# A decoder step on eight cores: two token blocks' memory projections, block by block or pass by pass

## The chip, the cores and the metric

One Trainium2 chip, all 8 cores, one program on each with its own share of the tokens and no exchange between them. The metric is the device time in microseconds of the slowest core. A change below 1 to 2% needs repeated runs to be seen.

## What is computed

One step of a two-layer decoder trunk in float32 for a prompt of 512 tokens and 8 samples of 4 tokens, D = 1024. Layer 0 mixes tokens by sliding-window attention (12 query heads, 4 key/value heads, sinks, QK norm, rotary), layer 1 by a short gated convolution. Beside the mixer, each layer has a 4-head cross-attention into 256 memory tokens, and after it an MLP of width 4096. The part that the change touches is the projection of the memory tokens to keys and values, which depends on no layer's output:

```python
def _mem_kv(mem, g, w_kv, k_g):
    n = mem.shape[0]
    kv = _rms_norm(mem, g) @ w_kv                 # 256 x 1024 times 1024 x 512, for each layer
    mk = kv[..., :X_DIM].reshape(n, N_MEM, N_X_HEADS, HEAD_DIM)
    mv = kv[..., X_DIM:].reshape(n, N_MEM, N_X_HEADS, HEAD_DIM)
    return _rms_norm(mk, k_g), mv
```

`trunk`, for a prompt and for samples: `x += concat(mixer(h), cross_attend(qx, mk, mv)) @ w_out`, then `x += relu(norm(x) @ w_up)**2 @ w_down`, with `h @ w_in` giving q, k, v and qx.

## The kernel before, in words

Each core handles 70 rows (64 own prompt tokens, 4 sample tokens, 2 halo tokens), 128 more halo tokens for keys and values, and all 256 memory tokens.

**Weights come as units.** All weights lie in 92 units of 128 x 2048 float32 (1 MB), in the order of use; a unit holds four slices of 128 x 512, numbered j = 0 to 3. Units 0 and 1 are keys and values, 2 to 5 the queries (two panels, q0 and q1), 6 and 7 layer 0's memory projection, 8 and 9 layer 1's, then the output projection, the MLP, the convolution layer. A unit is loaded into one of 12 stage buffers by the SP queue, which waits for `w_used` (units that TensorE is done with) when the buffers are taken. Each float32 product is made of three passes of fp32r matmuls, hi*hi, lo*hi and hi*lo of rows and weights. ScalarE makes a unit's high part (`split_hi`, `halves_hi`; 4 buffers), VectorE the low part in place of the staged unit (`split_lo`, `halves_lo`). Units 1, 4 and 5 are split in halves with semaphores of their own, the memory units in quarters, since each slice is multiplied by a gain on the way.

**Every engine runs a written order.** There is no planner. Each engine's program is a list of calls, executed in order; an engine that waits for a semaphore holds up all that stands behind it.

**Banks.** Panels write one PSUM bank of two (`acc`), in turn by their place in the list `PANELS`: kv, kvh, q0, q1, m0 block 0, m0 block 1, m1 block 0, m1 block 1, and so on. A bank is taken by `acc_take` (L387), which waits until ScalarE has read the panel two places before:

```python
i = PANELS.index(key)
if i >= 2:
    before = PANELS[i - 2]
    if before in ACT_READ:
        pe.wait_ge(acc_free, acc_read(before))
```

Transposes go to four other banks (`tp`), in the order of the list `TP`.

**The memory part.** `turn_mem` (L434) transposes the 256 x 1024 memory tokens in four groups of four; ScalarE copies each bank as the high part (`mem_hi`, L819), VectorE subtracts for the low part (`mem_lo`, L1130). TensorE calls `turn_mem` between units 2 and 3, inside panel q0 (L545). `memory(l)` (L468) returns 16 steps of three matmuls: (unit, slice j, block b), with j ahead of b, so that a step is one slice for one block of 128 tokens. Step (0, 0, b) takes block b's bank. For layer 0 the eight steps of unit 6 are called in the order 0, 2, 4, 6, 1, 3, 5, 7 (L549), that is all of block 0 and then all of block 1; those of unit 7 in order, after the transposes of the keys (kT). For layer 1 the 16 steps are spread between the pieces of the attention (L596 to L639), so that TensorE has work while ScalarE and VectorE do the softmax. When block 0 is whole, `m_whole` releases ScalarE's `read_memory(l, 0)`; `w_used` releases that of block 1.

**ScalarE's order around it** (L889 to L911): root for the halo keys; `mem_hi(0)`; `halves_hi(4)`; `mem_hi(1)`; `halves_hi(5)`; square and read of q0; `split_hi(6)`; square and read of q1; `split_hi(7)`; sums of squares of the memory tokens; root for the queries; copy of kT; `split_hi(8)`; `read_memory(0, 0)` and `(0, 1)`; copy of qT; `split_hi(9)`; copy of qx.

**VectorE's order** (L1195 to L1239): keys (norm, rotary); `halves_lo(4)`; `mem_lo(0)`; `halves_lo(5)`; `split_lo(6)`; `mem_lo(1)`; `split_lo(7)`; norm and rotary of the queries (`q_done`); units 8; the scores.

Of the kernel before, what the change touches and what calls it, by code (L numbers as in the profile page):

```python
# [24 lines left out]
T = OWN + ST + HALO  # L25
# [11 lines left out]
NW = 512  # L37
GROUPS = FF // NW
KU = 4
# [12 lines left out]
U_KV, U_Q, U_MEM = 0, 2, (6, 8)  # L52
# [4 lines left out]
NSTG, NHI = 12, 4  # L57
# [29 lines left out]
def build_kernel(nc, xm, xh, mem, wst, ca, cb, kcT, vc, xkT, xv, o_y, o_kv, o_kc, o_vc, o_m, o_cv):  # L87
# [13 lines left out]
    w_stage, w_lo = [], []  # L101
# [4 lines left out]
    w_hi = [place(f"w_hi{i}", [128, UNIT], f32r)[0] for i in range(NHI)]  # L106
# [76 lines left out]
    with ExitStack() as ctx:  # L183
# [49 lines left out]
        def mem_part(n, j):  # L233

            l = int(n >= U_MEM[1])
            return (KU - 1) * (2 * l + n - U_MEM[l]) + j + 1
# [49 lines left out]
        @block.sync  # L286
        def _(sp):
            def weights(n):

                if n >= NSTG:  # L290
                    sp.wait_ge(w_used, n - NSTG + 1)
                sp.dma_start(w_stage[n % NSTG][:, :], wst[n]).then_inc(w_in[n % NSTG], 16)

            sp.dma_start(x[0:T, :], xm).then_inc(ld["x"], 16)
            for j in range(2):
                w = slice(j * 2 * NW, (j + 1) * 2 * NW)
                sp.dma_start(w_stage[0][:, w], wst[0, :, w]).then_inc(w_in[0] if j else w_first, 16)
            sp.dma_start(xhalo[:, :], xh).then_inc(ld["xh"], 16)
            weights(1)
            weights(2)  # L300
            sp.dma_start(con_b[:, 0:B_FIRST], cb[:, 0:B_FIRST]).then_inc(ld["cb"], 16)
            weights(3)
            sp.dma_start(memx[:, :, :], mem).then_inc(ld["mem"], 16)
            weights(4)
            weights(5)
            sp.dma_start(con_b[:, B_FIRST:B_MSELF], cb[:, B_FIRST:B_MSELF]).then_inc(ld["cb_rest"], 16)
            for n in range(6, 8):
                weights(n)
            sp.wait_ge(tp_full, TP.index(("xh", 1)) + 1)
            sp.dma_start(kT[:, :, H + T:KEYS], kcT).then_inc(ld["kc"], 16)  # L310
            sp.dma_start(vcs[:, :], vc).then_inc(ld["vc"], 16)
            sp.dma_start(con_b[0:T, B_MSELF:B_N], cb[0:T, B_MSELF:B_N]).then_inc(ld["masks"], 16)
            weights(8)
            def cached_keys(l):
                sp.dma_start(mkT[:, :, NMEM:XKEYS], xkT[:, l]).then_inc(ld["xk"], 16)

            cached_keys(0)
            for n in range(9, NSTG):
                weights(n)

            sp.wait_ge(n_ssq, R_MEM + 2)
            sp.wait_ge(tp_full, TP.index(("mem", 3)) + 1)
            sp.dma_start(xvs[:, :, :, :], xv).then_inc(ld["xv"], 16)
            for n in range(NSTG, U_MEM[1] + 1 + NSTG):
                weights(n)

            sp.wait_ge(tp_full, TP.index(("sx0", 1)) + 1)
            cached_keys(1)
            for n in range(U_MEM[1] + 1 + NSTG, NU):
                weights(n)  # L330
            for i, (a, b) in enumerate(Y_PARTS):

                sp.wait_ge(x_add, 7 + i)
                sp.dma_start(o_y[:, a:b], x[0:T1, a:b]).then_inc(out_y, 16)
            sp.wait_ge(out_y, 16 * len(Y_PARTS))
            sp.wait_ge(out_a, 16 * 4)

        @block.tensor
        def _(pe):
# [47 lines left out]
            def acc_take(key):  # L387
# [6 lines that stand above are left out]
                    else:  # L394
                        pe.wait_ge(x_add, 4 * int(before[0][1]) + before[1] + 1)
                return acc[i % 2]
# [71 lines left out]
            def memory(l):  # L468

                outs = [acc_bank((f"m{l}", b)) for b in range(2)]  # L470

                def step(i, j, b):
                    if (i, j) == (0, 0):
                        acc_take((f"m{l}", b))
                    if (j, b) == (0, 0):
                        pe.wait_ge(m_lo, 2 * i + 2)
                    if b == 0:
                        pe.wait_ge(*((w_mem_lo, mem_part(U_MEM[l] + i, j)) if j + 1 < KU else (w_los, U_MEM[l] + i + 1)))
                    mm = half_unit(outs[b][:, :], U_MEM[l] + i, lambda k: mT_hi[:, k, b * 128:(b + 1) * 128],
                                   lambda k: mT_lo[:, k, b * 128:(b + 1) * 128], range(4 * i, 4 * i + 4), i == 0, i == 1, j, j + 1)  # L480
                    if (j, b) == (KU - 1, 1):
                        mm.then_inc(w_used, 1)
                    elif (i, j) == (1, KU - 1):
                        mm.then_inc(m_whole, 1)

                return [lambda i=i, j=j, b=b: step(i, j, b) for i in range(2) for j in range(KU) for b in range(2)]

            def turn_qx(l):
                bank = tp_take(f"qxT{l}", (qxT_out, l + 1))
# [52 lines left out]
                                       start=(t == 0), stop=(t == 1))  # L542
                mm.then_inc(pv, 1)

            panel("q0", U_Q, T, between=turn_mem)  # L545
            panel("q1", U_Q + 2, T)
            steps = memory(0)

            for n in (0, 2, 4, 6, 1, 3, 5, 7):  # L549
                steps[n]()  # L550

            pe.wait_ge(k_done, 2)
# [3 lines left out]
                mm = pe.transpose(bank[:, c * (H + T) + H:(c + 1) * (H + T)], z[0:T, 1024 + c * 128:1024 + (c + 1) * 128], ident[0:T, 0:T])  # L556
            mm.then_inc(tp_full, 1)

            for n in range(8, 16):
                steps[n]()  # L560
            def self_scores(i):

# [38 lines left out]
                mm = pe.transpose(bank[:, c * T:(c + 1) * T], z[0:T, c * 128:(c + 1) * 128], ident[0:T, 0:T])  # L601
            mm.then_inc(tp_full, 1)
            steps[0]()
            steps[1]()
            steps[2]()
            turn_qx(0)
            steps[3]()
            pe.wait_ge(kT_out, 1)
            pe.wait_ge(qT_out, 1)
            pe.wait_ge(ld["kc"], 16)  # L610
# [1 line left out]
            for i in range(0, NQH, 4):  # L612
                self_scores(i)
                self_scores(i + 2)
                if i == 4:
                    turn_mk(0)
                if i < 8:
                    steps[4 + i // 2]()
                    steps[5 + i // 2]()
            cross_scores(0)  # L620
            steps[8]()
            steps[9]()
            turn_p(0)
            steps[10]()
            turn_p(1)
            steps[11]()
            self_values(0)
            turn_p(2)
            steps[12]()
            self_values(1)  # L630
            turn_p(3)
            steps[13]()
            self_values(2)
            steps[14]()
            self_values(3)
            turn_px(0, 0)
            steps[15]()
            pe.wait_ge(ld["xv"], 16)
            turn_px(0, 1)  # L639

# [116 lines left out]
        def _(act):  # L757
# [131 lines left out]
            square_acc(s[:, 256:512], "kvh", H, R_HALO, U_KV + 2, 256)  # L889
            read_acc(z[:, 1536:2048], "kvh", H, R_HALO, U_KV + 2)  # L890
            root_heads("kh", H, 4)
            mem_hi(0)
            halves_hi(4)
            mem_hi(1)
            halves_hi(5)
            square_acc(q_sq[0:T, 0:512], "q0", T, R_MAIN, U_Q + 2, 512)
            read_acc(z[0:T, 0:512], "q0", T, R_MAIN, U_Q + 2)
            split_hi(6)
# [177 lines left out]
        def _(dve):  # L1076
# [121 lines left out]
            invert_heads("kh", H, 4)  # L1198
            keys("kh", H, 1536, 256, 2)
            halves_lo(4)  # L1200
            mem_lo(0)
            halves_lo(5)
            split_lo(6)
            mem_lo(1)
            split_lo(7)
# [448 lines left out]
```

## Time and profile before

| | us |
|---|---|
| three runs | 328.60, 343.51, 328.58 (median 328.60) |
| the profiled execution | 328.69 |
| its span, slowest core | 326.9 |
| spans of all cores | 325.3 to 326.9 |
| TensorE busy | 313.9 |
| VectorE busy | 264.3 |
| ScalarE busy | 251.4 |

The profile shows one execution, on its slowest core, core 1. Times are from the start of the span. In a timeline, a row is a start, a length, the engine, the line, the operation with its output and inputs, and how often it is repeated; in square brackets stands how long the engine was idle before it and who ended that. PE is TensorE, DVE VectorE, ACT ScalarE. A matmul's length holds the time in the pipeline: the next starts some 0.23 us after it, while its own length is 0.39. Most matmuls are recorded under L369 to L371, the three passes of a helper.

### The profile page before, as it was taken

How to read it: one execution, taken by the hardware profiler on the slowest of the kernel's cores; microseconds unless marked ns; L12 is line 12 of the kernel's file. 1: busy time of each engine (PE TensorE's matmuls, PEld its weight loads, DVE VectorE, ACT ScalarE, POOL GpSimd, SP SyncE). 2: the span in 40 equal slices, each digit the busy share in tenths (PEclk: the TensorE clock that was granted, in tenths of full speed). 3: DMA queues.
4: the chain of work that ended last, by engine and by line, in shares of the span. 5: the costliest groups of instructions: out<-in, count | busy, mean ns of one | idle time of the engine just before them, and what ended most of it. 6: DMA issues, size and time to landing. Idle time of an engine off the chain costs nothing.

```text
span 326.9 us, 4190 instructions; the slowest of 8 cores (325.3 to 326.9 us)
## 1 busy us (share of the span) xinstructions
PE 313.9 (96%) x1590; PEld 197.6 (60%) x1590; DVE 264.3 (81%) x271; ACT 251.4 (77%) x306; POOL 24.3 (7%) x39
## 2 busy tenths in 40 slices
PE   8798999999999999999999999899999999999995
PEld 3465687777656666666666555565566656656662
DVE  2569998886797879877978987899988987797782
ACT  2798889896788866966887698988878696679660
POOL 0030104411045000000000000000000000000000
PEclk9999999999999999999999999999999999999999
DMA  7999999999999999999999999999999999999101
GB/s 178 317 333 340 331 301 330 328 344 324 333 351 347 332 322 345 346 330 354 339 348 341 345 346 342 327 328 335 338 342 354 336 348 346 344 328 327 53 2 34
DMA packets 15891, 101.22 MB, mean 310 GB/s; under 512 B 1820, under 2 KB 3306, under 8 KB 4096
## 3 DMA queue, kind: packets, MB, share of 16 engines
q1 hardware_dynamic: 15456, 100.33, 91.4%
q0 software_dynamic: 272, 0.54, 0.4%
q8 instruction: 13, 0.21, 0.2%
q10 hardware_dynamic: 144, 0.09, 0.1%
q14 instruction: 6, 0.05, 0.0%
HBM read 100.14 MB, written 0.82 MB: 309 GB/s over the span
## 4 chain that ended last, share of the span: by engine, by line
PE 70%; DVE 14%; ACT 6%; DMA 6%; issue 2%; SPq 1%; DVEq 0%; ACTq 0%
PE acc L369 13%; PE acc L370 12%; PE acc L371 12%; PE dn L369 9%; PE dn L370 9%; PE dn L371 9%; DMA w_stage<-wst 6%; DVE w_lo L1091 5%; ACT w_hi L759 4%; DVE w_lo L1106 3%; PE tp L670 1%; PE tp L570 1%; DVE w_lo L1169 1%; ACT p_x L826 1%; DVE xT_lo L1117 1%
## 5 line engine op out<-in xcount | busy, mean ns | idle before, releaser
L1091 DVE TENSOR_TENSOR w_lo<-w_stage,w_hi 128x2048 fp32r<-128x2048 f32 x77 | 173.5, 2292 | 25.7 <-ACT w_hi L759 25.7
L759 ACT ACTIVATE w_hi<-w_stage 128x2048 fp32r<-128x2048 f32 (+2 forms) x94 | 165.7, 1799 | 7.5 <-PE acc L371 4.4
L369 PE MATMUL acc<-w_hi,xT_hi 128*70 128x512 f32 (+1 forms) x192 | 77.1, 401 | 5.0 <-DVE w_lo L1169 1.6
L370 PE MATMUL acc<-w_hi,xT_lo 128*70 128x512 f32 (+1 forms) x192 | 75.5, 393 | 0.0
L371 PE MATMUL acc<-w_lo,xT_hi 128*70 128x512 f32 (+1 forms) x192 | 75.5, 393 | 0.0
L369 PE MATMUL dn<-w_hi,uT_hi 128*70 128x512 f32 (+1 forms) x128 | 50.6, 396 | 0.0
L370 PE MATMUL dn<-w_hi,uT_lo 128*70 128x512 f32 (+1 forms) x128 | 50.4, 393 | 0.0
L371 PE MATMUL dn<-w_lo,uT_hi 128*70 128x512 f32 (+1 forms) x128 | 50.3, 393 | 0.0
L369 PEld LDWEIGHTS acc<-w_hi,xT_hi 128*70 128x70 f32 (+1 forms) x192 | 26.7, 139 | 24.1 <-issue 5.9
L371 PEld LDWEIGHTS acc<-w_lo,xT_hi 128*70 128x70 f32 (+1 forms) x192 | 26.7, 139 | 17.8
L370 PEld LDWEIGHTS acc<-w_hi,xT_lo 128*70 128x70 f32 (+1 forms) x192 | 26.7, 139 | 14.6
L759 ACT ACTIVATE uT_hi<-tp 128x280 fp32r<-128x280 f32 (+1 forms) x16 | 6.5, 404 | 34.4 <-PE tp L670 34.4
L371 PEld LDWEIGHTS dn<-w_lo,uT_hi 128*70 128x70 f32 (+1 forms) x128 | 17.8, 139 | 12.0
L370 PEld LDWEIGHTS dn<-w_hi,uT_lo 128*70 128x70 f32 (+1 forms) x128 | 17.8, 139 | 11.5
L369 PEld LDWEIGHTS dn<-w_hi,uT_hi 128*70 128x70 f32 (+1 forms) x128 | 17.7, 139 | 11.6
L1106 DVE TENSOR_TENSOR w_lo<-w_stage,w_hi 128x1024 fp32r<-128x1024 f32 x14 | 16.9, 1215 | 1.2 <-ACT w_hi L759 1.2
L369 PE MATMUL acc<-w_hi,mT_hi 128*128 128x512 f32 x32 | 13.6, 425 | 0.0
L369 PE MATMUL acc<-w_hi,oT_hi 128*70 128x512 f32 (+1 forms) x32 | 12.8, 399 | 0.4 <-DVE oT_lo L1289 0.4
L371 PE MATMUL acc<-w_lo,oT_hi 128*70 128x512 f32 (+1 forms) x32 | 12.6, 393 | 0.0
L370 PE MATMUL acc<-w_hi,oT_lo 128*70 128x512 f32 (+1 forms) x32 | 12.6, 393 | 0.0
L371 PE MATMUL acc<-w_lo,mT_hi 128*128 128x512 f32 x32 | 12.6, 392 | 0.0
L370 PE MATMUL acc<-w_hi,mT_lo 128*128 128x512 f32 x32 | 12.6, 392 | 0.0
(161 smaller groups left out, 333.6 us busy)
## 6 DMA issues: line engine op xcount, KB each, us to landing
w_stage<-wst SPq DMA_DIRECT2D x91, 1024.0 KB, 16.4
w_stage<-wst SPq DMA_DIRECT2D x2, 512.0 KB, 7.4
memx<-mem SPq DMA_DIRECT2D x1, 1024.0 KB, 19.9
xhalo<-xh SPq DMA_DIRECT2D x1, 512.0 KB, 9.7
mkT<-xkT SPq DMA_DIRECT2D x2, 256.0 KB, 19.8
xvs<-xv SPq DMA_DIRECT2D x1, 512.0 KB, 10.6
x<-xm SPq DMA_DIRECT2D x1, 280.0 KB
con_b<-cb SPq DMA_DIRECT2D x1, 192.0 KB, 14.5
```

Source lines behind the costliest of these rows:

```text
L369: pe.matmul(out, a_hi, w_hi[sh][:, w], start=(first and j == 0), stop=False)
L370: pe.matmul(out, a_lo, w_hi[sh][:, w], start=False, stop=False)
L371: mm = pe.matmul(out, a_hi, w_lo[sl][:, w], start=False, stop=(last and j == KU - 1))
L570: mm = pe.matmul(banks[p][0:T, a:b], qT[r, int(part > 0), c, :], kT[r, kv // 2, k:k + b - a], start=(part == 0), stop=(part == 2))
L670: mm = pe.transpose(bank[:, c * rows:(c + 1) * rows], u_act[0:rows, g % 2, c * 128:(c + 1) * 128], ident[0:rows, 0:rows])
L759: return act.activation(out, in_, ACT.Copy, **kw)
L826: return act.activation(dst, src, ACT.Exp, bias=smx[0:T, 0, stat:stat + 1], scale=-1.0, accum_out=smx[0:T, 1, stat:stat + 1])
L1091: ins = dve.tensor_tensor(w_lo[n % NSTG][:, :], w_stage[n % NSTG][:, :], w_hi[n % NHI][:, :].bitcast(f32), ALU.subtract)
L1106: ins = dve.tensor_tensor(w_lo[n % NSTG][:, w], w_stage[n % NSTG][:, w], w_hi[n % NHI][:, w].bitcast(f32), ALU.subtract)
L1117: dve.tensor_tensor(dst, src, hi.bitcast(f32), ALU.subtract).then_inc(n_lo, 1)
L1169: dve.tensor_tensor(w_lo[n][:, w], w_stage[n][:, w], w_hi[n % NHI][:, w].bitcast(f32), ALU.subtract).then_inc(w_los if j else w_half_lo, 1)
```

## The change

Six edits: the transfer of the memory tokens is issued after unit 4 and not before it; `turn_mem` is called between units 4 and 5 (in panel q1) and not between units 2 and 3; a step of `memory` is now one slice for both blocks, six matmuls that go to the two banks in turn within each pass, and the first step takes both banks; the 16 steps become 8, and their calls between the attention's pieces are regrouped; in ScalarE's order each half of the memory tokens' copies comes after a halved unit (`halves_hi(4)`, `mem_hi(0)`, `halves_hi(5)`, `mem_hi(1)`); in VectorE's order `mem_lo(0)` comes after `halves_lo(5)`.

```diff
@@ sync
             weights(3)
+            weights(4)
             sp.dma_start(memx[:, :, :], mem).then_inc(ld["mem"], 16)
-            weights(4)
             weights(5)
@@ tensor, memory(l)
-                def step(i, j, b):
-                    if (i, j) == (0, 0):
-                        acc_take((f"m{l}", b))
-                    if (j, b) == (0, 0):
+                def step(i, j):
+                    n = U_MEM[l] + i
+                    k, w = 4 * i + j, slice(j * NW, (j + 1) * NW)
+                    first, last = (i, j) == (0, 0), (i, j) == (1, KU - 1)
+                    if first:
+                        for b in range(2):
+                            acc_take((f"m{l}", b))
+                    if j == 0:
                         pe.wait_ge(m_lo, 2 * i + 2)
-                    if b == 0:
-                        pe.wait_ge(*((w_mem_lo, mem_part(U_MEM[l] + i, j)) if j + 1 < KU else (w_los, U_MEM[l] + i + 1)))
-                    mm = half_unit(outs[b][:, :], U_MEM[l] + i, lambda k: mT_hi[:, k, b * 128:(b + 1) * 128],
-                                   lambda k: mT_lo[:, k, b * 128:(b + 1) * 128], range(4 * i, 4 * i + 4), i == 0, i == 1, j, j + 1)
-                    if (j, b) == (KU - 1, 1):
+                    pe.wait_ge(*((w_mem_lo, mem_part(n, j)) if j + 1 < KU else (w_los, n + 1)))
+                    for part, (rows, weights) in enumerate(((mT_hi, w_hi[n % NHI]), (mT_lo, w_hi[n % NHI]), (mT_hi, w_lo[n % NSTG]))):
+                        for b in range(2):
+                            mm = pe.matmul(outs[b][:, :], rows[:, k, b * 128:(b + 1) * 128], weights[:, w],
+                                           start=(first and part == 0), stop=(last and part == 2))
+                            if last and (part, b) == (2, 0):
+                                mm.then_inc(m_whole, 1)
+                    if j == KU - 1:
                         mm.then_inc(w_used, 1)
-                    elif (i, j) == (1, KU - 1):
-                        mm.then_inc(m_whole, 1)
-                return [lambda i=i, j=j, b=b: step(i, j, b) for i in range(2) for j in range(KU) for b in range(2)]
+                return [lambda i=i, j=j: step(i, j) for i in range(2) for j in range(KU)]
@@ tensor, order of the calls
-            panel("q0", U_Q, T, between=turn_mem)
-            panel("q1", U_Q + 2, T)
+            panel("q0", U_Q, T)
+            panel("q1", U_Q + 2, T, between=turn_mem)
             steps = memory(0)
-            for n in (0, 2, 4, 6, 1, 3, 5, 7):
+            for n in range(4):
                 steps[n]()
...
-            for n in range(8, 16):
+            for n in range(4, 8):
                 steps[n]()
...
             steps[0]()
+            turn_qx(0)
             steps[1]()
-            steps[2]()
-            turn_qx(0)
-            steps[3]()
...
                 if i < 8:
-                    steps[4 + i // 2]()
-                    steps[5 + i // 2]()
+                    steps[2 + i // 4]()
             cross_scores(0)
-            steps[8]()
-            steps[9]()
+            steps[4]()
             turn_p(0)
-            steps[10]()
             turn_p(1)
-            steps[11]()
+            steps[5]()
             self_values(0)
             turn_p(2)
-            steps[12]()
+            steps[6]()
             self_values(1)
             turn_p(3)
-            steps[13]()
             self_values(2)
-            steps[14]()
+            steps[7]()
             self_values(3)
             turn_px(0, 0)
-            steps[15]()
             pe.wait_ge(ld["xv"], 16)
             turn_px(0, 1)
@@ scalar
+            halves_hi(4)
             mem_hi(0)
-            halves_hi(4)
+            halves_hi(5)
             mem_hi(1)
-            halves_hi(5)
             square_acc(q_sq[0:T, 0:512], "q0", T, R_MAIN, U_Q + 2, 512)
@@ vector
             halves_lo(4)
+            halves_lo(5)
             mem_lo(0)
-            halves_lo(5)
             split_lo(6)
```

## Rows read from the trace of the kernel before

**Rows 1.** The page: the span, and TensorE's, VectorE's and ScalarE's busy time.
```profile
span 326.9 us, 4190 instructions; the slowest of 8 cores (325.3 to 326.9 us)
PE 313.9 (96%) x1590; PEld 197.6 (60%) x1590; DVE 264.3 (81%) x271; ACT 251.4 (77%) x306; POOL 24.3 (7%) x39
```

**Rows 2.** Waits, whole span: engine, line, whom for, us in total, times, longest.
```profile
ACT w_hi L759 <- DMA w_stage<-wst: 3.2, 4, 1.2
...
SPq L292 <- PE acc L371: 151.9, 49, 12.3
```

**Rows 3.** Timeline of TensorE, 26 to 51 us.
```profile
26.39 1.91 PE L441 MATMUL tp<-con_a,memx 128*128 128x128 f32 x16
...
32.27 0.42 PE L369 MATMUL acc<-w_hi,xT_hi 128*70 128x512 f32 x1 [1.20 <-DVE w_lo L1169]
...
35.65 0.45 PE L369 MATMUL acc<-w_hi,xT_hi 128*70 128x512 f32 x1 [0.42 <-DVE w_lo L1169]
...
38.49 0.40 PE L369 MATMUL acc<-w_hi,mT_hi 128*128 128x512 f32 x1
...
43.98 0.27 PE L555 MATMUL tp<-con_a,z 128*128 128x128 f32 x1
...
44.29 0.48 PE L369 MATMUL acc<-w_hi,mT_hi 128*128 128x512 f32 x1
...
49.87 0.54 PE L601 MATMUL tp<-con_a,z 70*128 70x70 f32 x6
50.33 0.47 PE L369 MATMUL acc<-w_hi,mT_hi 128*128 128x512 f32 x1
```

**Rows 4.** Timeline of ScalarE, 30 to 51 us.
```profile
30.49 1.08 ACT L759 ACTIVATE mT_hi<-tp 128x512 fp32r<-128x512 f32 x2
31.45 2.02 ACT L759 ACTIVATE w_hi<-w_stage 128x1024 fp32r<-128x1024 f32 x2
...
33.93 0.67 ACT L759 ACTIVATE z<-acc,rstd 70x512 f32<-70x512 f32 x1
...
38.69 0.69 ACT L811 ACTIVATE q_sq<-acc,rstd 70x512 f32<-70x512 f32 x1 [1.31 <-PE acc L371]
...
39.85 2.56 ACT L759 ACTIVATE w_hi<-w_stage,con_a 128x512 fp32r<-128x512 f32 x4
...
49.39 1.37 ACT L759 ACTIVATE zm<-acc,rstd 128x512 f32<-128x512 f32 x2 [1.32 <-PE acc L371]
```

**Rows 5.** Timeline of VectorE, 30 to 50 us.
```profile
30.91 2.35 DVE L1169 TENSOR_TENSOR w_lo<-w_stage,w_hi 128x1024 fp32r<-128x1024 f32 x2
...
34.37 2.35 DVE L1169 TENSOR_TENSOR w_lo<-w_stage,w_hi 128x1024 fp32r<-128x1024 f32 x2
36.64 2.73 DVE L1096 SCALAR_TENSOR_TENSOR w_lo<-w_stage,con_a,w_hi 128x512 fp32r<-128x512 f32 x4
...
48.57 0.96 DVE L1225 TENSOR_TENSOR z<-z,q_sq 70x768 f32<-70x768 f32 x1
```

**Rows 6.** Timeline of TensorE at the start: matmuls on zeros, before any weight is there.
```profile
5.74 2.76 PE L425 MATMUL dn<-still 128*128 128x512 bf16 x12
```

**Rows 7.** Timelines of TensorE and VectorE in the attention, 60 to 77 us.
```profile
70.06 0.55 PE L590 MATMUL dn<-pT,z 128*64 128x198 f32 x2 [0.25 <-ACT pT L759]
...
76.29 0.41 PE L530 MATMUL tp<-con_a,p_x 70*128 70x70 f32 x4
...
60.85 0.42 DVE L1246 CUSTOM_DVE_ANT_0 p_s<-tp,con_b,nsink 70x198 f32<-70x198 f32 x1 [0.54 <-PE tp L570]
```

**Rows 8.** Windows, core 1, then core 3: busy time by engine, granted clock, DMA share, GB/s.
```profile
28.00:36.00 8.00, 6.38 (x29) 3.54 (x28) 7.79 (x16) 7.80 (x12) 0.48 (x2) 1.00 0.98 327
...
322.00:323.00 1.00, 0.44 (x2) 0.00 (x0) 0.53 (x2) 0.00 (x0) 0.00 (x0) 1.00 0.22 84
...
325.00:327.00 2.00, 0.00 (x0) 0.00 (x0) 0.00 (x0) 0.00 (x0) 0.00 (x0) 0.50 0.04 15
```

**Rows 9.** Windows, core 1, in the first MLP.
```profile
120.00:160.00 40.00, 40.00 (x183) 24.35 (x182) 32.70 (x19) 32.33 (x26) 0.00 (x0) 1.00 1.00 340
```

## The prediction

> **What bounds the kernel now.** I read the page's totals first: TensorE is busy for 313.9 of 326.9 us, more than any other engine [rows 1]. Next the waits: ScalarE waits for weight transfers only 4 times, 3.2 us in all, while the queue that issues them waits 151.9 us in 49 pieces for TensorE to free a buffer [rows 2]. So transfers wait for TensorE and not the reverse, and a microsecond that TensorE loses early is not found again later in the transfers. What is left to read is where TensorE stands still around the edit, and that is read from the timelines of the three engines between 26 and 52 us [rows 3 to 5].
>
> There the order is: unit 4 (first half of panel q1) starts at 32.27 after 1.20 us of waiting for VectorE's low part; unit 5 starts at 35.65 after 0.42 us for the same reason; then the memory projections run without a gap, 38.49 to 43.98, transposes of kT, 44.29 to 49.87 [rows 3]. VectorE takes unit 4 at 30.91 (2.35 for its two halves) and unit 5 at 34.37; in the 1.2 us between stand two subtractions for the memory tokens [rows 5]. The transposes of the memory tokens (26.39, 1.91 us for 16) [rows 3] stand inside panel q0, long before anybody needs them.
>
> **The change part by part.**
>
> *Unit 4 ahead of the memory tokens in the transfers.* Unit 5, issued behind both, is being split at 31.45 without a wait [rows 4], and VectorE takes unit 4 only at 30.91 [rows 5], since it had the keys to do before. Unit 4 coming some 3 us sooner and the tokens later changes nothing, as neither is late: 0. The number of transfers is the same.
>
> *The transposes move from q0 to q1, and ScalarE's order.* This is the first term. Before, ScalarE copied the tokens' first two banks ahead of unit 4. Now the transposes stand behind all of unit 4, and ScalarE's copy of the first two banks still stands ahead of its split of unit 5. ScalarE is in order, so unit 5 waits for TensorE to finish unit 4:
> - unit 4 still starts at 32.27, as VectorE sets that [rows 3, 5]. Its 12 matmuls take 2.8 us, as unit 5's (35.65 to 38.49 is 2.84); the transposes start at 35.1;
> - the first bank is full after a quarter of 1.91 us and the release, about 0.6: 35.7;
> - ScalarE copies two banks (0.96 from 30.49 to 31.45): 36.65; the first half of unit 5 takes half of 2.02, with its tail 1.06: 37.7 [rows 4];
> - VectorE's half takes half of 2.35, with its tail 1.22: 38.95 [rows 5]. TensorE starts unit 5 at about 39.05, against 35.65: **3.4 us late**.
>
> What was to be gained is small: VectorE's two subtractions no longer stand ahead of unit 5, but they covered only 0.42 us of waiting. The transposes themselves (1.7 us) lie in this wait.
>
> *Both banks at once.* This is the second term. The banks of the memory outputs are those of q0 and q1, and one is taken only when ScalarE has read its last content. Before, the first four steps write only q0's bank, and q1's is asked for at 38.49 + 4 x 0.69 = 41.2, when ScalarE had read it (squares from 38.69, read 0.67 from 39.3, done at 40.0). Now the first pass needs both. Unit 5 lasts 2.84 us (35.65 to 38.49) [rows 3], so q1 is whole at 42.1. ScalarE, from 36.65 on: split of unit 5 1.9 (31.45 to its end, less the tail), copies of the other two banks 0.96, square and read of q0 1.25 (0.69 and 0.67 less tails), split of unit 6 2.5, square and read of q1 1.25, the last with its tail [rows 4]: 38.55, 39.5, 40.75, 43.25, 44.5. So TensorE starts the memory projections at about 44.55, against 38.49: **6.05 us late**, the 3.4 among it. Is VectorE later still? From 38.95 it has the other half of unit 5 (1.1) and two memory subtractions (1.2): 41.25. Unit 6, which ScalarE begins at 40.75 and hands over in quarters of 0.65, follows at 41.5, and its first quarter (2.73 / 4) is there at 42.2 [rows 5]. It is not.
>
> The two memory units and kT take 11.38 us (38.49 to 49.87) as before, so TensorE comes to the transposes of q at 55.95. VectorE's queries are ready 12.9 us after it begins unit 6 (36.64 to 48.57 and 0.96) [rows 5], so at 54.4: no wait is added. Two queues also come later: SP, which waits for ScalarE's sums over the tokens (after the split of unit 7, so some 4.5 us late) before it issues units 12 and on, and GpSimd, which squares layer 0's keys after both reads. The first has room, as ScalarE hardly waits for transfers [rows 2], and the second's result is wanted only at the layer's memory keys, after the first scores: 0 for both.
>
> *The same in layer 1.* Its first step now needs both layer 0 outputs read. Before, ScalarE starts the first read at 49.39, 0.48 ahead of TensorE's end, and the two take 1.37; only the first is waited for, and TensorE goes on at 50.33 without a gap [rows 3, 4]. Now the first block's last matmul comes two matmuls nearer to the end (0.46): reads from 55.93 to 57.3, first step at 57.4, against 50.33: **7.05 us late**.
>
> *The alternation itself.* 96 matmuls before and after; each still loads its own rows. In the trace, 24 of them with a bank change at most once take 5.49 us (38.49 to 43.98), and 24 with a change after every third 5.58 (44.29 to 49.87) [rows 3]: 0.01 us for a change at most, some 70 more changes, +0.9 us. On the other side, 12 dummy matmuls of the same width, without accumulation, take 2.76 us with about 0.25 of tail, 0.21 each [rows 6]; if alternating reached that, 96 x 0.015 = -1.4 us. I take 0, the nearer row. The Trainium skill, "TensorE: Matmul & The Clock Gate", section "A second HAM failure mode: psum-queue depth-cycling", reports a kernel whose cycling through banks left such idles that the clock went up and down. By it this part would cost more; the row with the changes does not show it.
>
> *Half as many steps between the attention's pieces.* The same matmuls are regrouped. One wait goes: TensorE stood 0.25 us before the second value product (70.06) [rows 7], and the second half-step now fills it; and one half-step goes ahead of the last transposes of p_x (76.29), which come so much sooner. The fillers moved away from between the transposes of p uncover nothing, since the sums and copies they wait for are ready by a half-step. Between 0.25 and 0.7; I take **-0.4 us**.
>
> *Does the delay reach the end?* From the scores on, VectorE and ScalarE wait for TensorE's scores and TensorE then for them, so all three go with the latest. After 80 us TensorE is nearly continuous. The delay stays: 7.05 - 0.4 = 6.65. The profiled execution took 328.69 us (span 326.9 and 1.8 around it), which is also the median of the runs, 328.6. **Forecast: 335.3 us**, 2.0% slower.
>
> **The rivals.**
>
> *A clock drop.* In the new order TensorE stands idle three times for 2.3 to 2.5 us: from the end of unit 3 (29.8, as the transposes no longer delay it) to 32.27, after the transposes to 39.05, and from 42.1 to 44.55. All of 28 to 36 us was granted the full clock before, with 1.20 us as the longest wait; on core 3 TensorE has 0.44 us of work in 322 to 323 and none after, and the clock granted from 325 on is 0.50, the lower of 1.2 and 2.4 GHz [rows 8]. So the clock falls once the engine has stood still, and I ask what that costs here. Unit 5's 12 matmuls at 0.46 in place of 0.23 take 2.8 us more, of which ScalarE's split of unit 6 covers 1.2: +1.6, **336.9 us**. Against it: transposes stand in the longest stretch, and work follows each. The Trainium skill, same page, "HAM oscillation — how this bites in real kernels", says that waits between bursts put the engine back to the low clock, so that each burst starts cold. By that rule it comes out here; the full clock through the shorter waits neither shows nor excludes it.
>
> *Part of it is taken up in the attention.* VectorE's queries come 4.9 us late, TensorE's first step of layer 1 7.05. If the softmax and not the scores sets the pace there, the last term (1.0) goes: **334.3 us**. For it: TensorE waits for a copy at 70.06. Against it: at 60.85 VectorE has waited 0.54 us for TensorE's scores [rows 7].
>
> *Alternating is faster*, by the 1.4 us above: **333.9 us**.
>
> *Not slower.* If transfers set the pace later on, they swallow the delay. From 120 to 160 us they move 340 GB/s with all engines busy [rows 9], so a unit (1.049 MB) takes 3.08 us, and TensorE, with 12 matmuls of 0.23 and a few transposes, some 2.85: the lead shrinks by 0.2 us a unit, some 7 us in the 32 units of an MLP. It decides whether the lead ends within an MLP: then TensorE waits there whatever came before, and only the regrouping shows, **328.3 us**. Against it: such waits would be ScalarE's for transfers, 3.2 us in all [rows 2].
>
> **How the numbers follow.** Forecast 0.53 (334.5 to 336.2), clock 0.20, part taken up 0.15, alternation 0.08, not slower 0.04. The range 332.5 to 338.0 leaves out the last and the far end of the clock case, where memory matmuls are slowed too; its lower end is alternation and take-up together, 332.9, and a little. A 2% difference, about what a measurement can tell, is 335.2 us, in the middle of the likeliest case: of it a little over half is above, and nearly all of the clock case. Slower 0.50, same 0.48, faster 0.02.
>
> **What would show it.** Right: unit 5 starting near 39 us with VectorE idle about 4 us before it; the transposes of memory tokens near 35; a gap of about 2.5 us before the first memory matmul, which follows ScalarE's read of q1; the transposes of q near 56, the first step of layer 1 right after the second read of layer 0; and then the same distances as before to the end. Wrong: memory matmuls less than 4 us late, a pitch under 0.22 us in them, a granted clock under 1 between 36 and 48 us, or the distance from scores to the output projection shorter by more than 1 us.

## The result, and the profile after

338.5 us (median of 338.49, 338.11, 338.45 and 338.82) against 328.6: 1.030 times the time before, 95% interval 1.0281 to 1.0313. The change makes the kernel slower by 9.85 us. The forecast was 335.3, its range ended at 338.0; direction and place were right, 3.2 us are missing.

The page, of core 7, one of the three slowest cores (rows of before: [rows 1]), with the granted clock in tenths in 40 slices of 8.4 us:

```profile
span 336.4 us, 4192 instructions; the slowest of 8 cores (333.7 to 336.4 us)
...
PE 317.4 (94%) x1590; PEld 199.7 (59%) x1590; DVE 263.6 (78%) x271; ACT 250.7 (75%) x306; POOL 24.0 (7%) x39
...
PEclk9999879999999999999999999999999999999999
```

The same 1590 matmuls take 3.5 us more of TensorE's time (317.4 for 313.9), and the clock is under 0.9 in two slices, 34 to 50 us. Neither is in the forecast's sum. TensorE's timeline on core 6, another of the three; it answers to [rows 3]:

```profile
31.57 0.67 PE L369 MATMUL acc<-w_hi,xT_hi 128*70 128x512 f32 x1 [2.13 <-DVE w_lo L1167]
32.04 0.63 PE L370 MATMUL acc<-w_hi,xT_lo 128*70 128x512 f32 x1
32.47 0.63 PE L371 MATMUL acc<-w_lo,xT_hi 128*70 128x512 f32 x1
...
35.69 0.39 PE L371 MATMUL acc<-w_lo,xT_hi 128*70 128x512 f32 x1
35.92 1.91 PE L441 MATMUL tp<-con_a,memx 128*128 128x128 f32 x16
39.90 0.45 PE L369 MATMUL acc<-w_hi,xT_hi 128*70 128x512 f32 x1 [2.07 <-DVE w_lo L1167]
...
45.33 1.19 PE L484 MATMUL acc<-w_hi,mT_hi 128*128 128x512 f32 x2 [2.44 <-ACT z L757]
46.32 1.06 PE L484 MATMUL acc<-w_hi,mT_lo 128*128 128x512 f32 x2
47.17 1.06 PE L484 MATMUL acc<-w_lo,mT_hi 128*128 128x512 f32 x2
...
58.33 0.54 PE L606 MATMUL tp<-con_a,z 70*128 70x70 f32 x6
59.66 0.70 PE L484 MATMUL acc<-w_hi,mT_hi 128*128 128x512 f32 x2 [0.80 <-ACT zm L757]
...
85.92 0.42 PE L543 MATMUL dn<-pxT,zm 128*64 128x66 f32 x4 [0.39 <-DVE pxT L1294]
...
87.67 0.45 PE L369 MATMUL acc<-w_hi,oT_hi 128*70 128x512 f32 x1
```

Three of the waits in brackets are the ones that were summed, and what released them is too: 2.07 us for VectorE's half of unit 5, 2.44 for ScalarE's read of q1 (`z`), 0.80 for ScalarE's read of layer 0's second block (`zm`). What the sum left out stands in the starts: matmuls of unit 4 follow each other at 0.43 us (32.04 to 32.47) and not at 0.23 (35.69 to 35.92), and the first memory pairs at 0.99 and 0.85 (45.33, 46.32, 47.17) and not at 0.46. That is the low clock. Windows of core 6, and below them core 2 in the same execution (start:end, length, busy time of TensorE, its loads, VectorE, ScalarE, GpSimd; granted clock, DMA share, GB/s); of before, [rows 8]:

```profile
30.00:32.00 2.00, 0.43 (x1) 0.31 (x2) 2.00 (x3) 0.00 (x0) 0.48 (x2) 0.88 1.03 364
32.00:34.00 2.00, 2.00 (x6) 1.17 (x5) 0.56 (x1) 0.00 (x0) 0.00 (x0) 0.50 0.96 315
34.00:36.00 2.00, 2.00 (x8) 1.10 (x7) 0.00 (x0) 0.00 (x0) 0.00 (x0) 0.77 0.97 343
...
44.00:46.00 2.00, 0.67 (x2) 0.60 (x3) 2.00 (x4) 2.00 (x5) 0.00 (x0) 0.79 1.02 348
46.00:48.00 2.00, 2.00 (x6) 1.57 (x5) 2.00 (x4) 2.00 (x4) 0.00 (x0) 0.50 0.97 172
48.00:50.00 2.00, 2.00 (x9) 1.61 (x8) 2.00 (x4) 1.97 (x6) 0.00 (x0) 0.85 1.00 311
...
28.00:36.00 8.00, 5.82 (x33) 3.82 (x31) 4.05 (x9) 1.94 (x4) 0.48 (x2) 1.00 0.97 328
36.00:44.00 8.00, 3.57 (x15) 2.09 (x16) 7.17 (x10) 8.00 (x14) 0.85 (x1) 1.00 1.00 335
44.00:50.00 6.00, 6.00 (x21) 4.77 (x20) 5.81 (x12) 4.55 (x10) 0.00 (x0) 0.72 1.02 273
```

0.50 is 1.2 of 2.4 GHz. On core 6 it is granted twice, each time in work that begins after more than 2 us without a matmul (2.13 and 2.44); behind the third such wait, 2.07 ahead of unit 5, all eight cores keep 1.00. Cores 0, 1, 3, 6 and 7 have both falls and spans of 336.0 to 336.4; cores 2, 4 and 5 keep the full clock through unit 4, and their spans are 334.5, 334.9 and 333.7, 1.9 us less at the median, in the same execution. So core 2 shows the first two waits without a fall:

```profile
31.24 0.42 PE L369 MATMUL acc<-w_hi,xT_hi 128*70 128x512 f32 x1 [2.12 <-DVE w_lo L1167]
...
38.01 0.45 PE L369 MATMUL acc<-w_hi,xT_hi 128*70 128x512 f32 x1 [2.07 <-DVE w_lo L1167]
...
43.44 0.71 PE L484 MATMUL acc<-w_hi,mT_hi 128*128 128x512 f32 x2 [2.42 <-ACT z L757]
```

From the start of unit 4 to that of unit 5 it takes 6.77 us, against 3.38 before: 3.39 later, and 3.4 was forecast. From the start of unit 4 to the first memory matmul it takes 12.20, against 6.22 before (32.27 to 38.49 in [rows 3]): 5.98 later, and 6.05 was forecast. Core 6 takes 13.76.

ScalarE's and VectorE's timelines on core 6 (of before, [rows 4] and [rows 5]):

```profile
36.56 1.09 ACT L757 ACTIVATE mT_hi<-tp 128x512 fp32r<-128x512 f32 x2 [7.63 <-PE tp L441]
37.53 2.00 ACT L757 ACTIVATE w_hi<-w_stage 128x1024 fp32r<-128x1024 f32 x2
39.42 1.09 ACT L757 ACTIVATE mT_hi<-tp 128x512 fp32r<-128x512 f32 x2
40.38 0.69 ACT L809 ACTIVATE q_sq<-acc,rstd 70x512 f32<-70x512 f32 x1
40.95 0.70 ACT L757 ACTIVATE z<-acc,rstd 70x512 f32<-70x512 f32 x1
41.52 2.56 ACT L757 ACTIVATE w_hi<-w_stage,con_a 128x512 fp32r<-128x512 f32 x4
43.97 0.69 ACT L809 ACTIVATE q_sq<-acc,rstd 70x512 f32<-70x512 f32 x1
44.54 0.70 ACT L757 ACTIVATE z<-acc,rstd 70x512 f32<-70x512 f32 x1
```

```profile
30.21 2.35 DVE L1167 TENSOR_TENSOR w_lo<-w_stage,w_hi 128x1024 fp32r<-128x1024 f32 x2
38.62 2.36 DVE L1167 TENSOR_TENSOR w_lo<-w_stage,w_hi 128x1024 fp32r<-128x1024 f32 x2 [6.06 <-ACT w_hi L757]
```

ScalarE stands idle for 7.63 us, from 28.93, since its next instruction is the copy of transposes that TensorE does only behind unit 4. Unit 5 is staged for most of that time: where its split was put first (in the last experiment below) it began at 30.88. VectorE then waits 6.06 us for ScalarE. After that ScalarE works without a gap, in the very order that the forecast added up, to the read of q1, which ends with 45.24. Transfers are no part of it: ScalarE waits for them 3.1 us in 3 pieces, about as before [rows 2].

The experiments ran on three other chips, on each of which one die was slower than the other, in the kernel before too; they are compared by the spans of the cores of the better die, as the median over all executions, beside the kernel before on that same die.

### The profile page after: what moved, and what is told of

Same layout as the page of the kernel before. It is cut to its first block, busy times and chain, and to the rows that moved or that the text cites. A ratio compares the mean times of both kernels' runs of the same rounds, so it can differ in the third digit from the quotient of the medians.

```text
span 336.4 us, 4192 instructions; the slowest of 8 cores (333.7 to 336.4 us)
## 1 busy us (share of the span) xinstructions
PE 317.4 (94%) x1590; PEld 199.7 (59%) x1590; DVE 263.6 (78%) x271; ACT 250.7 (75%) x306; POOL 24.0 (7%) x39
## 4 chain that ended last, share of the span: by engine, by line
PE 71%; DVE 13%; ACT 8%; DMA 4%; issue 3%; SPq 0%; DVEq 0%; ACTq 0%
PE acc L369 10%; PE acc L371 10%; PE acc L370 10%; PE dn L369 9%; PE dn L370 9%; PE dn L371 9%; PE acc L484 7%; DVE w_lo L1089 5%; ACT w_hi L757 4%; DMA w_stage<-wst 4%; DVE w_lo L1104 3%; PE tp L668 1%; PE tp L523 1%; PE tp L575 1%; ACT z L757 1%
## 5 line engine op out<-in xcount | busy, mean ns | idle before, releaser
L1104 DVE TENSOR_TENSOR w_lo<-w_stage,w_hi 128x1024 fp32r<-128x1024 f32 x14 | 16.9, 1215 | 1.2 <-ACT w_hi L757 1.2
L484 PE MATMUL acc<-w_hi,mT_hi 128*128 128x512 f32 x32 | 11.3, 435 | 3.2 <-ACT z L757 2.4
L1167 DVE TENSOR_TENSOR w_lo<-w_stage,w_hi 128x1024 fp32r<-128x1024 f32 x6 | 7.1, 1220 | 7.5 <-ACT w_hi L757 7.5
L1350 DVE TENSOR_TENSOR uT_lo<-tp,uT_hi 128x280 fp32r<-128x280 f32 (+1 forms) x16 | 7.1, 444 | 6.8 <-ACT uT_hi L757 6.6
```

What stands on the lines that cost most here:

```text
L484: mm = pe.matmul(outs[b][:, :], rows[:, k, b * 128:(b + 1) * 128], weights[:, w], start=(first and part == 0), stop=(last and part == 2))
L1104: ins = dve.tensor_tensor(w_lo[n % NSTG][:, w], w_stage[n % NSTG][:, w], w_hi[n % NHI][:, w].bitcast(f32), ALU.subtract)
L1167: dve.tensor_tensor(w_lo[n][:, w], w_stage[n][:, w], w_hi[n % NHI][:, w].bitcast(f32), ALU.subtract).then_inc(w_los if j else w_half_lo, 1)
L1350: dve.tensor_tensor(uT_lo[:, g % 2, :, 0:rows], src, hi.bitcast(f32), ALU.subtract).then_inc(u_lo, 1)
```

## The experiments

Theory: the forecast's three waits, and two falls of the clock that they bring about, 1.5 to 1.9 us each. Rival: the waits alone are longer than worked out, or the alternation itself costs time, and the clock is a symptom of little price.

**Alternation alone**: the kernel before with the new steps and their new places; transfers, transposes, ScalarE and VectorE stay.

```diff
-                def step(i, j, b):
...
+                def step(i, j):
...
+                    for part, (rows, weights) in enumerate(...):
+                        for b in range(2):
```

> The kernel before with the new memory steps and their new places in the attention, and nothing else moved: transfers, transposes, ScalarE's and VectorE's orders as before. My theory (both banks are asked for at once): the first memory matmul waits for ScalarE's read of q1, which ended near 39.95 us, so it starts near 40.0 in place of 38.5 (1.5 late); the first step of layer 1 waits for the second read as well, 1.0 more; the regrouping gives 0.4 back: about 330.7 us, clock 1.00 throughout, since no wait is longer than 1.5 us. Rival, all of the loss is from the moved transposes: 328.2 to 328.6. Rival, going from bank to bank makes each matmul slower: a pitch above 0.23 us in these matmuls, and over 331.5 us.

Measured: 334.51 against 334.38; on the better die 328.8 against 326.8 (28 spans of before): +2.0, where +2.1 was expected. TensorE on core 0:

```profile
39.34 0.70 PE L484 MATMUL acc<-w_hi,mT_hi 128*128 128x512 f32 x2 [1.40 <-ACT z L757]
...
52.10 0.70 PE L484 MATMUL acc<-w_hi,mT_hi 128*128 128x512 f32 x2 [0.80 <-ACT zm L757]
```

Two waits for banks, 1.40 and 0.80; between them the two units and kT take 11.42 us (39.34 to 50.76), against 11.38 before [rows 3]. A change of bank after every matmul costs nothing, and gains nothing. These two short waits bring no fall: the clock is 1.00 from 28 to 50 on that core.

**The move alone**: the changed kernel with the old steps.

```diff
-                def step(i, j):
+                def step(i, j, b):
...
-            for n in range(4):
+            for n in (0, 2, 4, 6, 1, 3, 5, 7):
```

> The changed kernel with the memory steps of before (block 0, then block 1, three matmuls a step, old places); transfers, transposes, ScalarE's and VectorE's orders as changed. My theory: unit 5 still waits for ScalarE's copies, which wait for unit 4 (3.4 us), the clock falls once, in unit 4, after the 2.3 us of waiting ahead of it (1.55 more on the slow cores); q1's read is no longer waited for, and the first memory matmul follows unit 6's low part at 5.3 to 5.4 us late; the queries, which VectorE finishes about 6 us late, then hold TensorE a little: about 334.9 us, one stretch at the lower clock and not two. Rival, the banks are the whole loss: 329 us. Rival, the falls of the clock come with any move: two stretches at the lower clock, 336.5 us.

Measured: 339.02 against 334.38; better die 331.7 against 326.8, +4.9, where +6.3 was expected. TensorE on core 0:

```profile
31.49 0.42 PE L369 MATMUL acc<-w_hi,xT_hi 128*70 128x512 f32 x1 [2.09 <-DVE w_lo L1169]
...
38.26 0.45 PE L369 MATMUL acc<-w_hi,xT_hi 128*70 128x512 f32 x1 [2.07 <-DVE w_lo L1169]
...
41.55 0.48 PE L369 MATMUL acc<-w_hi,mT_hi 128*128 128x512 f32 x1 [0.30 <-DVE w_lo L1096]
```

Unit 5 starts 6.77 us after unit 4, 3.39 later than before: the forecast's 3.4 for this wait. The memory matmuls start 10.06 us after unit 4, for 6.22 before, so 3.84 later, with 0.30 us of waiting for VectorE behind unit 5. The expectation had 5.3 to 5.4 and a fall on the slow cores. Of this die's cores in that execution, core 1 had the low clock in unit 4 and core 2 in unit 5 (0.50 in 32 to 34 and in 40 to 42), cores 0 and 3 had no fall there.

**Half of the cause put right**: the changed kernel, but ScalarE splits unit 5 before it copies the tokens.

```diff
             halves_hi(4)
-            mem_hi(0)
             halves_hi(5)
+            mem_hi(0)
             mem_hi(1)
```

> The changed kernel, with ScalarE's split of unit 5 ahead of its first two copies of the memory tokens and nothing else changed. My theory: unit 5 is ready when TensorE comes from the transposes, so unit 5 starts with no wait, 2.3 us sooner; but ScalarE reaches the read of q1 only some 1.9 us sooner, since copies, q0 and unit 6 now stand behind the transposes; the first memory matmul waits longer, and the clock still falls twice (ahead of unit 4, and ahead of the memory matmuls): about 336.5 us. Rival, the order on ScalarE is the whole first term: 335.1 us or less. Rival, the second bank is the only thing that counts: 338.4.

Measured: 340.27 against 334.38 in time, better die 332.9 against 326.8, +6.1. TensorE on core 1:

```profile
30.50 0.42 PE L369 MATMUL acc<-w_hi,xT_hi 128*70 128x512 f32 x1 [2.07 <-DVE w_lo L1167]
...
40.81 1.19 PE L484 MATMUL acc<-w_hi,mT_hi 128*128 128x512 f32 x2 [2.82 <-ACT z L757]
```

From unit 4 to the first memory matmul it needs 10.31 us, 1.9 less than core 2 of the changed kernel. So the order of ScalarE gives back the 1.9 that was expected, and not the 3.4 of the rival. The span alone does not tell the two apart: +7.9 was expected, with two falls, and the rival said +6.5 or less. The wait ahead of the memory matmuls is longer (2.82 us), and the clock falls there on all four cores of the die, but in unit 4 on core 0 alone (0.52 in 34 to 36).

**Waits filled**: the changed kernel with matmuls on zeros, into a bank that nobody reads, in its three long waits.

```diff
+            def keep_busy(n):
+                for _ in range(n):
+                    pe.matmul(dn[0][:, 0:384], still2[:, 0:128], still2[:, :], start=True, stop=True)
...
+            keep_busy(12)                 # ahead of unit 4
+            ...                           # 12 behind turn_mem, 14 ahead of memory(0)
```

> The changed kernel, with matmuls on zeros into a free bank in TensorE's three long waits: 12 ahead of unit 4, 12 after the transposes, 14 ahead of the memory matmuls, each 0.16 us wide. They add work that is thrown away and take away no wait. My theory (forecast plus two falls of the clock): the granted clock stays 1.00 from 28 to 50 us on all cores, unit 4 and the first memory matmuls run at 0.23 us, and the time is what the forecast gave without a fall, 335.3 us, perhaps 0.3 more where the zeros overrun a wait. Rival, the low clock costs nothing because other engines are late anyway: 338.4 us with the clock at 1.00. Rival, matmuls on zeros don't hold the clock: 338.4 us with the same two low stretches.

Measured: 341.51 against 334.38; better die 333.65 against 326.75: +6.9, where the forecast without a fall says 6.65. Windows of its core 3:

```profile
28.00:36.00 8.00, 7.77 (x46) 5.08 (x45) 4.10 (x9) 1.88 (x4) 0.48 (x2) 1.00 0.96 321
36.00:44.00 8.00, 7.75 (x41) 4.30 (x39) 7.05 (x10) 8.00 (x14) 0.85 (x1) 1.00 1.01 331
44.00:50.00 6.00, 6.00 (x31) 4.91 (x30) 5.81 (x11) 5.01 (x12) 0.00 (x0) 1.00 1.01 294
```

With TensorE occupied the clock is 1.00 throughout, though the other engines are as late: unit 4 starts at 31.29 and the memory matmuls at 43.56, 12.27 us for the 12.20 of core 2 above. What is left is the forecast's sum. The changed kernel without zeros did not run on this chip, so what its falls cost is read from cores with and without one, above and below, and not from the difference of 6.9 and 9.85.

**Without the bank wait in layer 0**: alternation alone, with unit 6 block by block again and layer 1's first slice block by block.

```diff
+                    if (l, i) == (0, 0):
+                        ...               # block b: its bank, then its four slices
+                    elif (i, j) == (0, 0):
+                        for b in range(2):
+                            acc_take((f"m{l}", b))
+                            passes(i, j, (b,))
```

> The kernel before, with the pass-by-pass steps and their new places in the attention, but without either wait for a bank: unit 6 block 0 first and then block 1 (as before), and the first slice of layer 1 block by block; all other slices pass by pass. Transfers, transposes and the other engines' orders as before. My theory (alternating costs nothing, only asking for both banks at once does): the first memory matmul near 38.5 us, the first step of layer 1 without a wait, the regrouping's 0.4 us back: 328.2 us, 0.4 us under the kernel before. Rival, the alternation or the regrouping itself costs: 329 us or more, as part of the 2.0 us of the run with alternation alone.

Measured on another chip: 353.43 against 354.02; better die 326.85 against 326.25, +0.6, where -0.4 was expected: a miss. TensorE on core 6:

```profile
49.38 0.50 PE L481 MATMUL acc<-w_hi,mT_hi 128*128 128x512 f32 x1 [0.17 <-ACT zm L771]
51.46 0.31 PE L512 MATMUL tp<-con_a,z 70*128 70x70 f32 x2 [0.42 <-DVE z L1250]
61.42 1.95 PE L537 MATMUL tp<-mkT,qxT 64*70 64x256 f32 x16 [0.27 <-DVE soft_stats L1258]
76.25 0.42 PE L557 MATMUL dn<-pxT,zm 128*64 128x66 f32 x4 [0.38 <-DVE pxT L1308]
78.00 0.45 PE L369 MATMUL acc<-w_hi,oT_hi 128*70 128x512 f32 x1
```

Of the bank waits only 0.17 us is left, and the regrouping now shows its own price. The wait of 0.27 is in the kernel before as well; those of 0.42 (the cross queries are wanted half a step sooner than VectorE has them) and 0.38 (no half step is left between the transposes of p_x and the values that need them) are new, and one of 0.25 went [rows 7]. That is +0.55, and the stretch from the first layer 1 step to the output projection, 28.62 us for 28.08, is longer by 0.54.

**The same with VectorE taking unit 5 ahead of the tokens**, as the change orders it.

```diff
             halves_lo(4)
+            halves_lo(5)
             mem_lo(0)
-            halves_lo(5)
```

> As the kernel without a bank wait, and VectorE's order as changed (unit 5 ahead of the first two memory subtractions). My theory: the 0.4 us wait ahead of unit 5 goes and nothing takes its place, as unit 6 is not ready later; of it some 0.2 to 0.4 us is left at the queries, which VectorE finishes when it did: 327.8 to 328.0 us, the best so far. Rival: the queries hold TensorE as soon as it comes earlier, 328.2 us, the same as without this edit.

Measured: 353.13 against 354.02; better die 326.9, the same as without it, as the rival said; a gain of 0.2 to 0.4 was expected. The wait of 0.42 ahead of unit 5 is gone, but VectorE's queries are no sooner, and on core 6 layer 1's first step and the cross queries now wait 0.16 and 0.57 us for it. This part of the change is worth nothing.

**Only the first wait filled**: 12 matmuls on zeros ahead of unit 4.

```diff
+            keep_busy(12)
             panel("q1", U_Q + 2, T, between=turn_mem)
```

> The changed kernel with 12 matmuls on zeros ahead of unit 4 only. Theory, each fall costs some 1.5 us by itself: no fall in unit 4, one fall in the first memory matmuls; spans of an undisturbed die near 334.7 us, against 336.2 for cores with two falls and 333.5 for none. Rival, the fall in unit 4 is covered by other engines: spans stay near 336.2.

Measured: 359.94 against 354.02; better die 334.25 against 326.25, +8.0. Core 6:

```profile
31.05 0.42 PE L370 MATMUL acc<-w_hi,xT_hi 128*70 128x512 f32 x1 [0.15 <-DVE w_lo L1179]
...
33.85 1.91 PE L447 MATMUL tp<-con_a,memx 128*128 128x128 f32 x16
37.83 0.64 PE L370 MATMUL acc<-w_hi,xT_hi 128*70 128x512 f32 x1 [2.07 <-DVE w_lo L1179]
38.26 0.63 PE L371 MATMUL acc<-w_hi,xT_lo 128*70 128x512 f32 x1
...
43.77 0.70 PE L490 MATMUL acc<-w_hi,mT_hi 128*128 128x512 f32 x2 [1.40 <-ACT z L768]
```

One fall is left on each core of this die: on cores 5, 6 and 7 in unit 5 (36 to 42: 0.72, 0.72 and 0.79), behind the transposes and 2.07 us of waiting, and on core 4 in the memory matmuls. That the zeros moved it is not shown: the changed kernel without zeros, in the last experiment, has falls in unit 5 too. A fall in unit 5 is partly paid by the wait that follows, 1.40 instead of 2.42: from unit 5 to the first memory matmul core 6 takes 5.94 us (37.83 to 43.77) and core 4, which has no fall there, 5.42 (37.87 to 43.29). That fall costs 0.52.

**Only the last wait filled**: 14 such matmuls ahead of the memory projections.

```diff
             panel("q1", U_Q + 2, T, between=turn_mem)
+            keep_busy(14)
```

> The changed kernel with 14 matmuls on zeros ahead of the memory matmuls only. Theory, each fall costs some 1.5 us by itself: a fall in unit 4 on most cores, none in the memory matmuls; spans of an undisturbed die near 334.7 us, and 333.5 on cores where unit 4 escapes too. Rival, only the fall in the memory matmuls counts: all spans near 333.5.

Measured: 359.98 against 354.02; better die 334.45 against 326.25, +8.2. Here the four cores of one execution separate: core 5, with no fall anywhere, has a span of 332.1; cores 6 and 7, with the low clock in unit 4 (0.79 and 0.81 in 28 to 36), 334.4 and 335.0; core 4, with none there but 0.71 in 12 to 16, 334.5. Unit 4 takes 4.37 us on core 6 (31.14 to 35.51) and 2.79 on core 5 (30.63 to 33.42): one fall is 1.58 of the 2.3 between their spans, and 0.51 is the later start. And without one, the memory units and kT take 11.43 us (42.83 to 54.26 on core 5).

**The changed kernel again, beside both remedies at once**: on a third chip the changed kernel as it is, and with unit 5 split first, 12 matmuls on zeros ahead of unit 4 and 17 ahead of the memory projections.

```diff
             halves_hi(4)
-            mem_hi(0)
             halves_hi(5)
+            mem_hi(0)
             mem_hi(1)
...
+            keep_busy(12)
             panel("q1", U_Q + 2, T, between=turn_mem)
+            keep_busy(17)
```

> The changed kernel itself, as the measure for the next run on the same chip. Every theory: 338.5 us on an undisturbed chip; on an undisturbed die spans near 336 us for cores with two stretches at the lower clock, 334 to 335 with one, and no span under 333.5 unless a core has none.

> The changed kernel with ScalarE's split of unit 5 ahead of its copies of the tokens, and matmuls on zeros in the two long waits that are left (12 ahead of unit 4, 17 ahead of the memory matmuls). It gives the first term by itself, without a fall of the clock. My theory: of the 3.4 us ahead of unit 5 only 1.9 come back, as ScalarE's read of q1 is only that much sooner: spans of an undisturbed die near 331.7 us (333.6 with zeros in all waits, less 1.9), 333.8 us in time. Rival, the 3.4 us come back whole: spans near 330.2. Rival, q1's read holds the start in any order: 333.6.

Measured: 346.4 and 341.26, against 336.98 before; on the better die 336.1 and 333.8 against 328.7, +7.4 and +5.1. In the profiled executions that die has 335.0 to 336.5 and 332.2 to 332.7. The changed kernel's four cores show one fall each there (0.72 in 36 to 42 on cores 4 and 6, or 0.79 in 42 to 50 on cores 5 and 7), the other kernel's none (1.00 in both stretches), and from unit 4 to the first memory matmul core 5 takes 12.36 us and 10.47: 1.9 less, as expected of the order. That is most of the 2.3 us between the two medians; the rest, 0.4, would be the falls, two of which lie in unit 5, where they cost least. Both remedies together still leave a kernel slower than before, and on the better die no version of this family beat it.

## Why the prediction was right or wrong

*The step that failed is the clock.* The prediction summed 6.65 us with every matmul at full speed and set a fall aside as a rival: one, at unit 5, +1.6 us, 336.9, with a chance of 0.20, since "transposes stand in the longest stretch, and work follows each". The runs showed two falls, in unit 4 and in the first memory matmuls. Unit 4 takes 4.35 us (31.57 to 35.92) in place of 2.79 on core 2; the memory units and kT take 13.00 (45.33 to 58.33) in place of 11.43 at full clock: +1.56 and +1.57. The changed kernel shows the sign that the prediction itself had named, a clock under 1 between 36 and 48 us (0.50 in 46 to 48). The rival's 1.6 is near these two sizes by luck: it put all 12 matmuls of unit 5 at 0.46, 2.8 us more, and let ScalarE cover 1.2. In unit 4 only the first eight run at the low clock (starts 31.57 to 34.60) and nothing covers them, and a fall in unit 5 itself cost 0.52. So the rival had number, place and working wrong on this chip, and the falls belonged into the sum. The reason given against it does not hold: with the first wait filled, and in the changed kernel on the last chip, falls came right behind the transposes. The waits that the forecast itself had worked out, 2.3 to 2.5 us, were twice the longest that the rows of before had shown to be harmless (1.20, [rows 3, 8]), so the rows spoke for the rival more than the chance allowed. That the time is outside the range follows from it: the range left out "the far end of the clock case, where memory matmuls are slowed too", and that is what came.

The Trainium skill, "TensorE: Matmul & The Clock Gate", section "HAM oscillation — how this bites in real kernels", tells of a kernel whose bursts of matmuls each start cold after a wait for transfers, which it gives as some 3 to 5 us. The trace agrees in kind, at shorter waits: 0.50 behind 2.13 and 2.44 us, and 1.00 in the same places once they were filled; but also 1.00 behind 2.07 on all eight cores.

*The transposes and ScalarE's order*, forecast 3.4: right; 3.39 on core 2 and 3.39 with the move alone. Undoing ScalarE's order gave 1.9 back, twice.

*Both banks at once*, forecast 2.65, together 6.05: right; 2.59 and 5.98 on core 2. With the banks alone the wait is 1.40, as the read of q1 is then not delayed.

*Layer 1*, forecast 1.0: 0.87 (58.33 to 59.66 is 1.33, before 0.46). The take-up rival did not come: VectorE had the queries at 54.78, 3.55 us before TensorE's transposes of them, and the 0.87 stood.

*Alternation*, taken as 0: right; 11.42 us for 11.38, and the rival in which it is faster is out. The Trainium skill, same page, "A second HAM failure mode: psum-queue depth-cycling", tells of a kernel whose cycling through banks made the clock swing. Here 11.42 us with a change of bank at every matmul and the clock at 1.00 do not show it.

*The regrouping*, forecast -0.4: wrong in size, and in sign when it stands alone. In the changed kernel the stretch from the first layer 1 step to the output projection is 28.01 us for 28.08, -0.07; of the two new waits only that for `pxT` is left there, 0.39, as the late first step gives VectorE time for the cross queries. Alone it is +0.54. "The fillers moved away from between the transposes of p uncover nothing" held; the half step that stood ahead of the cross values did cover something.

*The delay reaches the end*: right. The sum on core 6 from unit 4 on is 7.54 to the first memory matmul (13.76 less 6.22: 5.98 and one fall), 1.62 (13.00 less 11.38, the other fall), 0.87 and -0.07: 9.96, against a span that is 9.5 longer than core 1's before, with a unit 4 that starts 0.70 sooner, and a median that is 9.85 higher. These are different cores, and 0.2 us of the span is not accounted for. *Not slower*, by transfers that swallow the delay, did not come: ScalarE's waits for them did not change.

## What to carry to other kernels

Moving work behind other work on one engine moves it on every in-order engine that touches it next: before a move, ask of each consumer's queue what stands behind the instruction that will now wait, here a staged and ready unit. A step that takes two buffers at once waits for the later one, so pairing two blocks in one step is bought with the time between their two releases. And where a forecast opens several waits on TensorE that are longer than any the profile shows as harmless, falls of the clock belong in the sum, as a term with a size and a chance, and not among the rivals alone: here they came behind two of three such waits on the slowest cores.

## What the runs showed of the hardware that was not expected

Waits of 2.1 to 2.4 us without a matmul were followed by 0.50, the low level of 1.2 GHz: in the profiled execution on five of eight cores in unit 4, and on all eight in the memory matmuls. Three cores had the same wait ahead of unit 4 (2.12 us on core 2, 2.09 on core 4, 2.23 on core 5, against 2.13 on core 6) and kept the full clock there: the same program has this fall on one core and not on the next, and nothing in the rows read told which. The time of a fall depends on where it lies: 1.56 to 1.58 us in unit 4 and 1.57 in the memory matmuls, 0.52 in unit 5, with the wait behind it. With the first or the last wait filled the kernel was 8.0 and 8.2 us over the one before on the same die, with one fall left on all four cores profiled in the one case and on two of four in the other; with all three filled, on another chip, 6.9. The waits of 1.40 and 0.80 us that alternation alone brings were followed by the full clock on every core of the better die in the execution profiled.
